# Decoder layer on one core: the order of value tiles, new keys, rotary queries and the first attention scores

**Trace summary.** The page is one execution under the profiler, slowest core; times in us unless marked ns, Lnnn a source line. Parts: engine busy times, 40 slices in busy tenths (PEclk is TensorE's granted clock), DMA queues, the critical chain, the costliest instruction groups (busy, mean ns, idle before and its releaser), DMA issues.

```text
span 1112.8 us, 21228 instructions
## 1 busy us (share of the span) xinstructions
PE 1088.5 (98%) x8172; PEld 939.9 (84%) x8172; DVE 581.0 (52%) x1021; ACT 466.3 (42%) x812; POOL 82.5 (7%) x124
## 2 busy tenths in 40 slices
PE   9999999889989999999999999999999999999998
PEld 8897888446567777777767999999999999999998
DVE  4331456476657666667657984343422343445554
ACT  4334233356556555556564443343211232223421
POOL 5300012123000000000000220000000000000000
PEclk9999999989999999999998999999999999999999
DMA  7664542326976877778841346545624654562222
GB/s 285 231 211 171 208 148 70 97 104 232 336 229 209 268 226 227 245 251 264 267 143 40 115 151 208 207 153 198 234 85 143 221 174 170 188 231 74 92 90 85
DMA packets 68591, 202.66 MB, mean 182 GB/s; under 512 B 7426, under 2 KB 40323, under 8 KB 67235
## 3 DMA queue, kind: packets, MB, share of 16 engines
q1 hardware_dynamic: 66338, 131.76, 35.8%
q0 software_dynamic: 2176, 69.90, 17.7%
HBM read 196.54 MB, written 72.13 MB: 241 GB/s over the span
## 4 chain that ended last, share of the span: by engine, by line
PE 87%; DVE 6%; issue 3%; ACT 2%; POOL 1%; DMA 0%; SPq 0%; POOLq 0%; DVEq 0%
PE ps L539 52%; PE ps L1313 14%; PE ps L1416 4%; PE ps L1301 2%; PE ps L1290 2%; PE ps L1370 1%; PE ps L1345 1%; PE ps L1364 1%; PE ps L475 1%; PE ps L1275 1%; PE ps L447 1%; PE ps L1270 1%; POOL xs L716 1%; PE ps L1188 1%; DVE att L1603 1%
## 5 line engine op out<-in xcount | busy, mean ns | idle before, releaser
L539 PE MATMUL ps<-aHi,wHi 128*128 128x272 f32 x1168 | 245.1, 291 | 0.2 <-DVE aLo L387 0.2
L539 PE MATMUL ps<-aHi,wLo 128*128 128x272 f32 x1168 | 241.6, 288 | 0.0
L539 PE MATMUL ps<-aLo,wHi 128*128 128x272 f32 x1168 | 240.9, 288 | 0.0
L421 ACT ACTIVATE wHi<-ring 128x1024 fp32r<-128x1024 f32 (+3 forms) x102 | 113.6, 1114 | 242.1 <-PE ps L539 215.4
L426 DVE TENSOR_TENSOR wLo<-ring,wHi 128x1024 fp32r<-128x1024 f32 (+3 forms) x102 | 141.1, 1383 | 140.2 <-ACT wHi L421 140.0
L539 PEld LDWEIGHTS ps<-aHi,wHi 128*128 128x128 f32 x1168 | 183.5, 188 | 8.4 <-issue 7.2
L539 PEld LDWEIGHTS ps<-aLo,wHi 128*128 128x128 f32 x1168 | 183.5, 188 | 0.0
L539 PEld LDWEIGHTS ps<-aHi,wLo 128*128 128x128 f32 x1168 | 182.5, 189 | 0.0
L1638 DVE TENSOR_REDUCE ssq<-att 128x8 f32<-128x512 f32 x128 | 87.2, 681 | 83.7 <-ACT att L906 83.7
L906 ACT ACTIVATE att<-ps 128x512 f32<-128x512 f32 x128 | 76.5, 597 | 104.5 <-PE ps L1313 103.9
L1313 PE MATMUL ps<-wkHi,pgHi 128*128 128x512 f32 x256 | 104.2, 407 | 1.6 <-DVE pgLo L1632 1.2
(11 more groups left out here) (266 smaller groups left out, 1465.3 us busy)
## 6 DMA issues: line engine op xcount, KB each, us to landing
out_o_cv<-in_cv POOLq DMA_DIRECT2D x16, 2044.0 KB, 9.4
ring<-in_wgu SPq DMA_DIRECT2D x44, 512.0 KB, 3.5
big<-in_pgt SPq DMA_DIRECT2D x128, 144.0 KB, 2.3
big<-in_pgl SPq DMA_DIRECT2D x128, 128.0 KB, 2.3
kv<-in_ck SPq DMA_DIRECT2D x8, 1792.0 KB, 10.0
ring<-in_win SPq DMA_DIRECT2D x21, 512.0 KB, 4.9
kv<-in_cv SPq DMA_DIRECT2D x8, 1024.0 KB, 5.6
kv<-in_cv SPq DMA_DIRECT2D x24, 256.0 KB, 6.1
```

The costliest lines, as they stand in the source:

```text
L421: nc.scalar.activation(wHi[:, u % 2, 0:width], ring[:, u % 2, 0:width], ACT.Copy).then_inc(w_hi, 1)
L539: ins = nc.tensor.matmul(pair[rows, a, 0:HT], w[:, c], xx[:, k, a * HT:(a + 1) * HT], start=(k == 0 and z == 0), stop=(k == nk - 1 and z = ...
```

**Timings so far.**

| what | value |
| --- | --- |
| time, median of 3 runs (lowest to highest) | 1120.57 us (1115.05 to 1124.1) |
| profiled execution, its own time | 1114.61 us |
| span of that execution's records | 1112.8 us |
| mean granted TensorE clock | 0.991 |
| TensorE busy (weight loads) | 1088.5 us, 98% (939.9 us, 84%) |
| VectorE busy | 581.0 us, 52% |
| ScalarE busy | 466.3 us, 42% |
| GpSimd busy | 82.5 us, 7% |
| chain that ended last, by engine | PE 87%, DVE 6%, issue 3%, ACT 2%, POOL 1% |

**Task.**

```python
a = rmsnorm(h, g_attn)
cq, ckv, kr, qs, ks, vs = split(a @ w_in)
q = rmsnorm(cq, g_qa) @ w_qb                      # 8 heads of 64 + 32
q_nope, q_rope = rmsnorm(q[..., :64]), rope(rmsnorm(q[..., 64:]))
latent, k_rope = rmsnorm(ckv), rope(rmsnorm(kr))
qs, ks = partial_rope(rmsnorm(qs)), partial_rope(rmsnorm(ks))
k_nope, v = rmsnorm(latent @ w_k), latent @ w_v    # "values" and "keys"
# A, prompt: softmax(scale * (q_nope k_nope + q_rope k_rope)) v, causal, blocks of 128 queries
# B, prompt: the same with qs, ks, vs and three dilations, merged
# new tokens: the same against 2048 cached positions, page by page
# then: output projection, SwiGLU, gated per-layer embedding
```

**Patch.** The work is the same; its order and some places change. New keys and latent rows move from behind the query tiles to the gap after input tile 12. The rotary query tiles get a root and reciprocal of their own after query tile 2 (of 0 to 5), and are spread, scaled and rotated amid query tiles 3 to 5 and just behind them. The squares of the input, which GpSimd sums, are taken in after input tile 4 instead of 3. The attention loop starts right after the query tiles: scores of unit 0, value tiles 0 and 1, scores of unit 1, value tiles 2 and 3. The banks of ps2 go to the rounds in the order in which they end, in turn, instead of one to A and one to B. The two score pairs change places, and the tiles of the probabilities too.

```diff
-            return ps[0] if x % 2 == 0 else ps[3]
+            return ps[3] if x % 2 == 0 else ps[0]
...
+        def query_rope_root():
+            nc.scalar.wait_ge(n_squ, sums_before[g_qr[-1] + 1])
+            nc.scalar.wait_ge(n_out, root_free[P_QH])
+            for a in range(2):
+                rows = query_rope_rows(a)
+                last = nc.scalar.activation(R[rows, root_slot(P_QH), 0:HT], ps[2][rows, 0, 0:HT], ACT.Sqrt,
+                                            bias=G[rows, G_EPS3:G_EPS3 + 1])
+            last.then_inc(n_rt, 1)
...
-            for t in range(2):
+                if h == 2:
+                    query_rope_root()
+            def value_copy(t):
                 act.wait_ge(v_mm, t + 1)
-                act.activation(vA[:, t, :], ps[1][:, t, :], ACT.Copy).then_inc(v_ev, 1)
+                act.activation(vA[:, t, :], ps[1][:, t % 2, :], ACT.Copy).then_inc(v_ev, 1)
+            value_copy(0)
             norm_root(P_QH)
...
+            value_copy(1)
             for n in range(len(units) + LAG_T):
...
+                if n == 1:
+                    value_copy(2)
+                    value_copy(3)
...
+            def new_keys():
+                pe.wait_ge(k_ev, HP)
+                for k in range(KC):
+                    last = mm(ps[3][0:NS, 0, :], uT[:, U_LAT + k, NP_:T], wK[:, k, :], start=(k == 0), stop=(k == KC - 1))
+                last.then_inc(nk_mm, 1)
+                for k in range(KC):
+                    last = pe.transpose(ps[3][0:NS, 1, k * P:(k + 1) * P], uT[:, U_LAT + k, NP_:T], cm(C_ID))
+                last.then_inc(tn_mm, 1)
...
-            pe_post = {... 3: each((x_sum, P_IN), (pe_sum, g_lat, 1)), 4: x_mean, ...
+            pe_post = {... 4: each((x_sum, P_IN), (pe_sum, g_lat, 1), (x_mean,)), ...
-                       12: each((pe_sum, g_ks[0]), (key_sum, 2), (key_sum, 3)),
+                       12: each((pe_sum, g_ks[0]), (key_sum, 2), (key_sum, 3), (new_keys,)),
+            pe_post.update({21: each((pe_sum, g_cq, 5), (x_sum, P_QH), (b_spread, 5))})
-                            24: each((pe_sum, g_qn[0])), 25: each((pe_sum, g_qn[1]))})
+                            24: each((pe.wait_ge, n_rt, rt_no[P_QR]), (pe_sum, g_qn[0]), (query_rope_spread, 0)),
+                            25: each((pe_sum, g_qn[1]), (query_rope_spread, 1))})
...
             pe_sum(g_qn[2])
-            pe.wait_ge(qb_ev, NQT - 1)
-            values_of(0)
-            values_of(1)
-            x_sum(P_QH)
-            pe_sum(g_qn[3])
-            pe.wait_ge(qb_ev, NQT)
-            values_of(2)
-            values_of(3)
-            pe.wait_ge(n_out, out_no[g_ks[-1]])
-            values_of(4)
...
-            pe.wait_ge(tn_ev, 1)
-            pe.wait_ge(kn_sq, 1)
-            pe_spread(g_qr[0])
-            pe_spread(g_qr[1])
+            pe.wait_ge(n_rope, rope_no[g_ks[-1]])
...
+                if n == 0:
+                    values_of(0)
+                    pe_sum(g_qn[3])
+                    values_of(1)
+                if n == 1:
+                    values_of(2)
+                    values_of(3)
...
-                    if i == 0 and p % HP:
-                        pe.wait_ge(a_o, rounds_done.index((p - 1, 3)) + 1)
+                    if m == 0:
+                        pe.wait_ge(n_rt, rt_no[P_QH])
+                    if i == 0 and rounds.index(p) >= 2:
+                        pe.wait_ge(a_o, rounds.index(p) - 1)
...
-                            last = mm(ps[2][z * HD:(z + 1) * HD, p // HP, i * P:(i + 1) * P],
+                            last = mm(ps[2][z * HD:(z + 1) * HD, rounds.index(p) % 2, i * P:(i + 1) * P],
...
+            dve_mid.update({16: new_key_recip, 24: lambda: query_ropes(6), 26: lambda: dve_rope(g_qr[0])})
...
-            dve_recip(P_QH)
-            v.wait_ge(kn_sq, 1)
-            v.tensor_reduce(rkN[:, :], tmp[0:NS, 1, 0:512].rearrange("p (h d) -> p h d", h=H), AX.X, ALU.add).then_inc(kn_ss, 1)
-            dve_scale(g_qr[0])
-            dve_scale(g_qr[1])
...
+            dve_rope(g_qr[1])
             for n in range(len(units) + LAG_PV + 1):
-                if n in QR_AT:
-                    dve_rope(g_qr[QR_AT.index(n)])
...
+                if n == 0:
+                    dve_recip(P_QH)
```

More of the change, by code:

```diff
@@ L227, in build @@
             "vs_mm", "vs_ev", "in_ev", "qb_ev", "k_mm", "k_ev", "v_mm", "v_ev"))
-        tn_mm, tn_ev, kn_sq, kn_ss = (sem(n) for n in ("latnew_mm", "latnew_ev", "knew_sq", "knew_ssq"))
+        tn_mm, tn_ev, nk_mm, kn_sq, kn_ss = (sem(n) for n in ("latnew_mm", "latnew_ev", "knew_mm", "knew_sq", "knew_ssq"))
         n_rr, kn_q, kn_s = sem("rot_read"), sem("keys_sq"), sem("keys_summed")
@@ L305, in build @@
         P_X, P_IN, P_S, P_QH, P_KH, P_OA, P_OB, P_F, P_P = range(len(packs))
+        P_QR = len(packs)
         pack_of = {g: (p, t) for p, gs in enumerate(packs) for t, g in enumerate(gs)}
-        roots = [P_IN, P_KH, P_S, P_QH, P_F, P_P]
+        roots = [P_IN, P_KH, P_S, P_QR, P_QH, P_F, P_P]
         rt_no = {p: i + 1 for i, p in enumerate(roots)}
@@ L322, in spread_pair @@
         def spread_pair(g):
-            return score_pair(side_place(QN_AT[g_qn.index(g)])) if g in g_qn else ps[2] if g == g_qr[1] else ps[3]
+            return score_pair(side_place(QN_AT[g_qn.index(g)])) if g in g_qn else ps[3]
         def row_of(g):
@@ L396, in norm_root @@
                 nc.scalar.wait_ge(n_squ, sums_before[g + 1])
-            if p in root_free:
+            if p == P_QH:
+                nc.scalar.wait_ge(n_bc, spread_no[g_qr[-1]])
+            elif p in root_free:
                 nc.scalar.wait_ge(n_out, root_free[p])
@@ L409, in norm_root, with query_rope_rows @@
                                             bias=G[rows, eps:eps + 1])
+            last.then_inc(n_rt, 1)
+        def query_rope_rows(a):
+            return slice(64 + 32 * a, 72 + 32 * a)
+        def query_rope_root():
[5 more added lines that the diff above has]
+                                            bias=G[rows, G_EPS3:G_EPS3 + 1])
             last.then_inc(n_rt, 1)
@@ L471, in pe_spread @@
             hw = q["w"] // 2
-            nc.tensor.wait_ge(n_rc, rt_no[p])
+            nc.tensor.wait_ge(n_rc, rt_no[P_QR if g in g_qr else p])
             for a in range(2):
@@ L500, in dve_recip, with query_rope_recip @@
             nc.vector.reciprocal(R[rows, root_slot(p), 0:w], R[rows, root_slot(p), 0:w]).then_inc(n_rc, 1)
+        def query_rope_recip():
+            rows = slice(query_rope_rows(0).start, query_rope_rows(1).stop)
+            nc.vector.wait_ge(n_rt, rt_no[P_QR])
+            nc.vector.reciprocal(R[rows, root_slot(P_QH), 0:HT], R[rows, root_slot(P_QH), 0:HT]).then_inc(n_rc, 1)
         def dve_scale(g):
@@ L564, in build @@
             units += [units_a[k]] + units_b[LEAD + k:LEAD + k + 1]
-        rounds_done = [u for u in units if u[1] == 3]
+        rounds = [p for p, i in units if i == 3]
         NEGM, SUM, REC1 = range(3)
@@ L571, in probs_of @@
         def probs_of(u, z):
-            k = 2 * (u % 3) + z
+            k = ((2, 4), (3, 5), (0, 1))[u % 3][z]
             return att[:, k, :] if k < 4 else prHigh[:, k - 4, :]
@@ L808, in x_root, with in_roots, new_key_root @@
                                bias=G[0:NS, G_EPS:G_EPS + 1]).then_inc(x_rt, 1)
+            def in_roots():
+                norm_root(P_IN)
+                x_root()
+            def new_keys():
+                norm_root(P_KH)
+                act.wait_ge(nk_mm, 1)
+                act.wait_ge(n_rope, rope_no[g_kr])
+                act.activation(tmp[0:NS, 1, 0:512], ps[3][0:NS, 0, :], ACT.Square).then_inc(kn_sq, 1)
+                act.wait_ge(tn_mm, 1)
+                act.activation(latNew[0:NS, :], ps[3][0:NS, 1, 0:KVL], ACT.Copy).then_inc(tn_ev, 1)
+            def new_key_root():
+                act.wait_ge(kn_ss, 1)
+                act.activation(rkN[:, :], rkN[:, :], ACT.Sqrt, scale=1.0 / NOPE, bias=G[0:NS, G_EPS:G_EPS + 1]).then_inc(k_rt, 1)
             def two_keys(n):
@@ L816, in two_vs @@
                 vs_copy(t + 1)
-            act_post = {3: lambda: norm_root(P_IN), 4: x_root, 7: lambda: two_vs(0), 8: lambda: two_vs(2), 9: lambda: vs_copy(4),
-                        10: lambda: two_keys(0), 11: lambda: two_keys(2), 12: lambda: norm_root(P_KH), D_CQ: lambda: norm_root(P_S)}
+            act_post = {4: in_roots, 7: lambda: two_vs(0), 8: lambda: two_vs(2), 9: lambda: vs_copy(4),
+                        10: lambda: two_keys(0), 11: lambda: two_keys(2), 12: new_keys, 13: new_key_root, D_CQ: lambda: norm_root(P_S)}
             in_dst = {D_KR: [U_KR], D_LAT: [U_LAT, U_LAT + 1], D_VS: [U_VS + i for i in range(HP)],
@@ L1137, in key_sum, with new_keys @@
                 last.then_inc(kn_s, 1)
+            def new_keys():
+                pe.wait_ge(k_ev, HP)
[5 more added lines that the diff above has]
+                last.then_inc(tn_mm, 1)
             def key_spread(n):
-                pe.wait_ge(k_ev, HP)
```

(76 more changed lines are left out.)

**Estimate beforehand.** TensorE was taken to bound the kernel almost everywhere; 4.5 us of idle time, 2.5 of clock, 2 of output-bank waits and 1.4 of GpSimd's wait made about 10 us, giving 1110.5 us, between 1103 and 1119.

**Outcome.** The edit saved 1.6% of the run time.

| | before | after |
| --- | --- | --- |
| time, median (lowest to highest) | 1119.52 us (1115.05 to 1124.1), 6 runs | 1101.41 us (1099.5 to 1103.07), 6 runs |
| profiled execution, its own time | 1114.61 us | 1100.52 us |
| span of its records | 1112.8 us | 1098.7 us |
| mean granted TensorE clock in it | 0.991 | 0.997 |
| TensorE busy | 1088.5 us | 1082.1 us |

The ratio of after to before is 0.9843, with a 95% interval of 0.9821 to 0.9866: faster by 1.6%, or 18 us by the medians. The two profiled executions differ by 14.1 us only, since the one of before was among its fastest.

What follows compares the result with a forecast made beforehand.

Steps and rivals of the forecast that it cites:

- About 2.5 us of the clock: Start of the attention, 204 to 240 us: about 2.5 us of TensorE's lost clock, some 4 us when weighed, would be regained.
- The waits for the output bank: Attention loop: 4.5 us of TensorE waits vanish, but VectorE's chain for the next unit ends just behind; 2 us counted.
- 4 to 5 of the 7 us of idle time: Start of the attention, 204 to 240 us: value tiles under the first softmax and rotations moved out remove 4 to 5 us.
- The wait for GpSimd's sum of squares, 1.4 us: Input tiles: TensorE's wait of 1.4 us goes wholly, because the sum is taken one tile later.
- Moved work costs the same in its new place: New keys and spreads, moved between TensorE's gaps: same cost in the new place, nothing removed from TensorE.
- The way to the other side, new gaps in the query tiles: VectorE's reciprocal delays query tiles' low weight parts, ScalarE's value copies sit between exponentials; TensorE idles, clock falls: 1126 us.

**Why the prediction was wrong.**

The direction was right and the places were right; the size was not. 10 us were forecast, to 1110.5 us with a range from 1103, and the kernel came to 1101.41 us, 18.1 us below before.

The main cause of the measured outcome is TensorE's clock. Before, TensorE stood still in short gaps at the start and the end of the prompt's attention, and behind them its granted clock fell from 1.00 to 0.50, that is from 2.4 to 1.2 GHz. It fell once more behind a wait just ahead of the output projection, which the change leaves as it was (3.4 us of missing clock in the first trace of before, 1.7 in that of the changed kernel). Over 43 executions of before, span times missing clock is 14.7 us on average; over the six of the changed kernel it is 3.5. So up to 11.2 of 16.4 us, by the means, are clock, and 5.2 us are waits and work. The 11.2 are an upper bound: in the two traces of before some 2 us of the missing clock fall where TensorE idles, in the trace of the changed kernel none, which leaves an estimate of 9 us. That the gaps bring the loss back was shown by putting them back. With the value tiles ahead of the loop, the rotations in it and one output bank for each group of heads, the changed kernel took 1114.47 us, and 14.2 us of its span were withheld by the clock again, while the rest of its span rose by 2.3 us only. There the clock was 0.50 from 236 to 248 us, right behind a wait of 2.02 us for an output bank.

Here the Trainium skill has a rule, in "TensorE: Matmul & The Clock Gate", section "What's actually happening": half speed is the default state, and activity releases it. The traces agree in the main: most stretches at 0.50 stand behind gaps. But two (near 290 us in the second trace of before and near 287 us with all three parts put back) stand behind 32 narrow matmuls (32 columns each), with no wait of TensorE in the 10 us ahead of them, so gaps are not the whole account of the clock. The same page of the Trainium skill, in "A second HAM failure mode: psum-queue depth-cycling", tells of a kernel whose short pauses between groups of matmuls let the clock swing between the two levels. Before and the kernel with all three parts put back (0.89, 0.78 and 0.78 between 204 and 260 us) look like that; that the two are the same effect is not shown.

Point by point:

- **"About 2.5 us of the clock".** This step, the gain in clock at the start of the attention, failed: over the whole kernel up to 11.2 us were measured. It was worked out from two stretches of one profiled execution, 204 to 240 us. In these stretches the missing clock went from 5.0 to 1.6 us, not far from the forecast; what was left out lies behind them and in other executions. That execution had a mean clock of 0.991 and 10 us withheld; most executions of before had 0.982 to 0.988. A second profile of before agreed with the first to 0.06 us up to the ninth of the attention's 32 units; then, behind the same wait of 2.02 us for an output bank, its clock fell to 0.50 and cost 4.1 us that the first does not show. The sum was also taken off a median of 1120.57 us, while the rows that it came from belong to an execution of 1114.61 us.
- **The waits for the output bank, "I count 2 us".** Right in kind, too small. With the banks alone put back the kernel took 1104.84 us, 3.4 us more than the changed kernel by the medians and 5.1 by the means, because two of its six executions took 1110 us. Put back on top of the other two parts they took it from 1108.71 to 1114.47 us, 5.8 us, and there the rest of the span did not grow at all (1098.5 and 1098.3 us), while the withheld clock rose from 7.1 to 14.2 us: most of the cost of these waits was clock.
- **"4 to 5 of the 7 us of idle time".** Right: 7.0 us of idle time between 204 and 240 us became 2.2. But the credit given to the 7.4 us of value tiles under the first softmax was misplaced. With the value tiles put ahead of the loop again, and all else as changed, the kernel took 1100.65 us: nothing lost. With VectorE's two rotations back in the loop alone it took 1105.04 us, with both put back 1108.71 us. So the value tiles seem to pay only where the rotations stand in VectorE's way. In the traces putting the tiles first delays the fourth unit's softmax by 1.5 us with the rotations out of the loop and by 2.5 us with them in it; the difference in time, 3.7 us by the medians and 2.4 by the means, is not clear of the spread of so few executions.
- **The wait for GpSimd's sum of squares, 1.4 us.** Right: the profiled executions differ by 1.55 us when input tile 12 is done.
- **Moved work costs the same in its new place.** Near enough: the changed kernel needs 2.8 us more between input tile 12 and the last query tile. Behind the query tiles new keys (1.90 us), latent rows (0.39), a wait (0.62) and spreads (1.19) had taken 4.1 us.
- **The way to the other side, new gaps in the query tiles.** It did not come. The changed kernel has no wait of TensorE for low weight parts there, though VectorE's reciprocal of 1.85 us stands amid them, and none for the value copies on ScalarE.

What stays open: why the same gap is followed by a fall of the clock in one execution and not in another, and why the clock falls at two places without a gap. Open as well is how the 3.4 us that lie between the kernel with all three parts put back (1114.47 us) and before (1117.91 us beside it) are shared among new keys, spreads and the sum of squares; the interval of their ratio, 0.9950 to 1.0001, just reaches no difference at all, and only the sum of squares has a number, 1.55 us. The runs with the value tiles first and with the rotations in the loop have four executions each; the difference between them is 4.4 us by the medians and 3.3 by the means.

**What to carry to other kernels.**

In this kernel a gap of 2 or 3 us in a TensorE that is otherwise full cost the wait and, on top, often the clock behind it, and the second part came in some executions only. So read the granted clock of several executions, not of one profile, before a sum is made: here one showed 0.991 where the usual value was 0.986. And where two changes cover the same wait, undo them singly and together: one that costs nothing when undone alone may still be doing work that the other hides. Here three parts cost 0.4, 3.7 and 5.1 us singly, by the means of four to six executions, and 13.0 us together.

**What the runs showed of the hardware that was not expected.**

The spread of the kernel before, 1110.3 to 1119.9 us of span over 43 executions, follows the granted clock from 0.993 down to 0.982. The six executions of the changed kernel spread over 3.6 us, with clocks from 0.999 to 0.995, where the six of before beside them spread over 9.1 us: the kernel came out steadier as well as faster. Kernels in between fall into groups by the clock: with the output banks alone put back, four executions took about 1104.7 us at 0.995 and two about 1109.9 us at 0.989, with the same program.
